# First block: head sums by transposes and VectorE, causal masks by VectorE, factor spreads moved; second block: gates in PSUM

### Which function is being tuned?

```python
def fox_mixer(q, k, v, f_logit, b_forget, q_norm, k_norm, out_norm):
    ...
    qh = rms_norm(q.astype(f32).reshape(Bsz, L, H, D), q_norm) * (D ** -0.5)
    kh = rms_norm(k.astype(f32).reshape(Bsz, L, H, D), k_norm)
    ...
    F = jnp.cumsum(log_f, axis=1)
    ...
        s = jnp.einsum('bqhd,bkhd->bhqk', qb, kh)
        s = s + (Fb.transpose(0, 2, 1)[..., None] - F_keys)
        q_pos = i * T + jnp.arange(T)
        s = jnp.where(k_pos[None, :] <= q_pos[:, None], s, -jnp.inf)
        p = jax.nn.softmax(s, axis=-1)
    ...
    return headwise_rms(o, out_norm, D).astype(dtype)
...
def ssd_mixer(...):
    ...
    return headwise_rms(y, norm_g, GROUP_W // G).astype(dtype)
...
def nsa_mixer(...):   # second block
    ...
    g = jax.nn.sigmoid(gates)
    return g[..., 0:1] * o_cmp + g[..., 1:2] * o_slc + g[..., 2:3] * o_win
```

### What does the change do?

All that follows is in the first block, except the last point. A head's squares are transposed by four 128x128 transposes in place of four matmuls by two columns, and VectorE totals the 512 columns in PSUM (tensor_reduce). Queries and keys get a bank each, and two reductions. The mask matmuls are gone, and with them three constant tiles; VectorE adds the mask in PSUM for two heads at once (128 x 512) after the scores, and ScalarE's exp of the ssd segments waits for that. The spreads of q and k move from slot 18 to 19, of ssd from 24 to 25, of fox from 26 to 27, of gla from behind slot 31 to the middle of slot 32, of sc from 32 to 34; VectorE's and ScalarE's steps on them move too. For ssd the factors are four, each over 128 channels. In the second block exp of the gates is written in place in PSUM, and VectorE's add and reciprocal read it there, for one half at a time.

```diff
-AFTER1 = {9: (("gla_z", 0),), 15: (("xsT", 3), ("qk_sums", 4)), 16: (("rowsT", 2),),
-          17: (("seg0", 0), ("seg1", 1), ("sc0", 7)), 18: (("fox_rq", 2), ("fox_rk", 3)), 19: (("seg2", 0), ("seg3", 1), ("sc1", 4)),
+AFTER1 = {9: (("gla_z", 0),), 15: (("xsT", 3), ("q_sums", 4)), 16: (("rowsT", 2), ("k_sums", 1)),
+          17: (("seg0", 0), ("seg1", 1), ("sc0", 7)), 19: (("fox_rq", 2), ("fox_rk", 3), ("seg2", 0), ("seg3", 1), ("sc1", 4)),
           21: (("ssd_y", 7),), 22: (("fox_o0", 4),), 23: (("fox_o1", 0), ("ssd_sums", 7)),
-          24: (("gla_kd", 1), ("gla_att0", 2), ("gla_att1", 3), ("ssd_r", 7)), 25: (("fox_sums", 4),), 26: (("fox_r", 4),),
-          27: (("gla_kv", 7),), 29: (("gla_o", 1),), 30: (("gla_sums", 2),), 31: (("gla_r", 2), ("sc_sums", 3)), 32: (("sc_r", 3),)}
+          24: (("gla_kd", 1), ("gla_att0", 2), ("gla_att1", 3)), 25: (("ssd_r", 7), ("fox_sums", 4)),
+          27: (("fox_r", 4), ("gla_kv", 7)), 29: (("gla_o", 1),), 30: (("gla_sums", 2),), 31: (("sc_sums", 3),), 32: (("gla_r", 2),), 34: (("sc_r", 3),)}
...
-            def mask_scores(out, mask):
-
-                ends = bass.AP(out.tensor, out.offset, [out.ap[0], (2 * P, 2), (1, P)])
-                pe.matmul(ends, identR[:], mask.unsqueeze(1).to_broadcast([P, 2, P]), start=True, stop=False, skip_group_check=True)
...
-                def sums(out, squares, at, groups):
-
+                def sums(name, squares):
+
+                    out = claim(pe, L, name)
                     for T in range(NT):
                         for t in range(2):
-                            c = at + T * 4 + t * 2
-                            mm = pe.matmul(out[:, c:c + 2], squares[:, t * SEQ + T * P:t * SEQ + (T + 1) * P], groups, start=(T == 0 and t == 0 and at == 0),
-                                           stop=True, skip_group_check=True)
-                    return mm
+                            c = T * SEQ + t * P
+                            mm = pe.transpose(out[:, c:c + P], squares[:, t * SEQ + T * P:t * SEQ + (T + 1) * P], ident)
+                    full(L, name, mm)
...
+                def spread_midway(c):
+
+                    return (lambda: branch_spread("gla")) if c == 32 else None
...
+            def add_mask(mask):
+
+                ends = twin[0][:].rearrange("p (h b n) -> p h b n", h=2, b=4)[:, :, 0:3:2, :]
+                return dve.tensor_tensor(ends, ends, bc(mask.unsqueeze(1).unsqueeze(1), [P, 2, 2, P]), ALU.add)
...
                     for e in range(2):
                         wait_full(dve, L, ("s", t, e))
+                    own.link(add_mask(c_("negq")))
                     S = two(twin[0][:])
...
+                def segments_masked(heads):
+
+                    for h in heads:
+                        wait_full(dve, L, f"seg{h}")
+                    add_mask(c_("negT")).then_inc(ev("segments_masked"), 1)
...
+                def summed_squares(name, sums, n):
+
+                    wait_full(dve, L, name)
+                    return dve.tensor_reduce(sums, psum(L, name)[:].rearrange("p (g n) -> p g n", g=n), AX, ALU.add)
+
                 def factors(b):
 
+                    n = 4 if b == "ssd" else 8
...
+                    own.link(summed_squares(name, sums[:, 0:n], n))
...
                     if c == 32:
                         wait_drained(dve, L, "gla_o")
                         scaled("gla")
-                        factors("sc")
                     if c == 33:
                         lower("gla", yhi[:, 2:4, :], ylo[:, 2:4, :])
+                        factors("sc")
+                    if c == 35:
                         wait_drained(dve, L, ("ip", DB))
                         scaled("sc")
-                    if c == 34:
                         lower("sc", thi[:, 0:2, :], tlo[:, 0:2, :])
...
-                        nc.scalar.activation(m2("gate", 64)[:, T * 32:T * 32 + 24], out[:, GW:GATED], ACT.Exp, scale=-1.0).then_inc(ev("gates_exp"), 1)
-                        drained(L, ("ip", m), nc.scalar.copy(m2("vsw", 512)[:, T * GW:(T + 1) * GW], out[:, 0:GW]))
+                        nc.scalar.copy(m2("vsw", 512)[:, T * GW:(T + 1) * GW], out[:, 0:GW])
+                        nc.scalar.activation(out[:, GW:GATED], out[:, GW:GATED], ACT.Exp, scale=-1.0).then_inc(ev("gates_exp"), 1)
```

More of the change, by code:

```diff
@@ L309, in build @@
         con = sb("con", [P, CON_W])
-        identR = sb("identR", [P, P], F32R)
-        maskR = sb("maskR", [P, P], F32R)
-        maskT = sb("maskT", [P, P], F32R)
         hhi = sb("hhi", [P, 2 * NCT * 2 * NCMP], F32R)
@@ L830, in spread, with early_tile @@
                 return mm
-            def early_tile(L, c, n, out):
+            def early_tile(L, c, n, out, midway=None):
                 if c in (2, 3):
@@ L836, in early_tile @@
                 else:
-                    fm_tile(L, n, out, ready=(lambda j: wait_drained(pe, L, ("norm", 1, j))) if c == 4 else None)
+                    fm_tile(L, n, out, ready=(lambda j: wait_drained(pe, L, ("norm", 1, j))) if c == 4 else None, midway=midway)
             def first_mixer(L):
@@ L850, in chunk @@
                     else:
-                        early_tile(L, c, n, out[:, c % 2 * SEQ:(c % 2 + 1) * SEQ])
+                        early_tile(L, c, n, out[:, c % 2 * SEQ:(c % 2 + 1) * SEQ], midway=spread_midway(c))
                 def gate_logits():
@@ L891, in segments @@
                     wait_drained(pe, L, "rows_scratch")
-                    for h in heads:
-                        mask_scores(out[h], maskT[:])
                     DL, DR = m1("DL", SEQ), m1("DR", SEQ)
@@ L896, in segments @@
                         rows = slice(32 * h, 32 * h + 4)
-                        pe.matmul(out[h][:, 0:SEQ], DL[rows, 0:P], DR[rows, :], start=False, stop=False, skip_group_check=True)
+                        pe.matmul(out[h][:, 0:SEQ], DL[rows, 0:P], DR[rows, :], start=True, stop=False, skip_group_check=True)
                     for h in heads:
@@ L935, in pair_scores @@
                     wait_drained(pe, L, "fox_rk")
-                    pe.wait_ge(ev("mask_ready"), L.each)
                     FL, FR = m1("FL", SEQ), m1("FR", SEQ)
-                    for e in range(2):
-                        mask_scores(out[e], maskR[:])
                     for T, cols in ((0, slice(0, P)), (1, slice(P, 3 * P))):
@@ L942, in pair_scores @@
                             rows = half_rows(e)
-                            pe.matmul(out[e][:, cols], fT[rows, 0, t, T * P:(T + 1) * P], fT[rows, 1, t, 0:(T + 1) * P], start=False, stop=False, skip_group_check=True)
+                            pe.matmul(out[e][:, cols], fT[rows, 0, t, T * P:(T + 1) * P], fT[rows, 1, t, 0:(T + 1) * P], start=(T == 0), stop=False, skip_group_check=True)
                     for T, cols in ((0, slice(0, P)), (1, slice(P, 3 * P))):
@@ L961, in branch_sums @@
                 def branch_sums(b):
-                    out = claim(pe, L, f"{b}_sums")
                     pe.wait_ge(ev(f"{b}_squares"), L.l * (2 if b == "fox" else 1) + (2 if b == "fox" else 1))
                     c = (b in ("fox", "sc")) * 512
-                    full(L, f"{b}_sums", sums(out, m1("sq", 1024)[:, c:c + 512], 0, ones[:, 0:2] if b == "ssd" else c_("half")))
+                    sums(f"{b}_sums", m1("sq", 1024)[:, c:c + 512])
                 def branch_spread(b):
@@ L972, in branch_spread, with keys_and_queries_spread @@
                     full(L, f"{b}_r", spread(out, factors_of(b)))
+                def keys_and_queries_spread():
+                    for i, name in enumerate(("fox_rq", "fox_rk")):
+                        out = claim(pe, L, name)
+                        wait_drained(pe, L, "q_sums")
+                        full(L, name, spread(out, factors_of("qk")[:, i * 512:(i + 1) * 512]))
+                def spread_midway(c):
+                    return (lambda: branch_spread("gla")) if c == 32 else None
                 def keys_turned():
@@ L1040, in first_mixer @@
                         turn_probs(L, TURNED1[c], m1("P", 1536)[:, TURNED1[c] * 768:(TURNED1[c] + 1) * 768])
-                    if c == 27:
-                        gla_states_wait()
                     if c < CHUNKS1:
@@ L1050, in first_mixer @@
                                 wait_drained(pe, L, f"{BRANCHES[i]}_r")
-                            acc_slot(L, FFN_SLOTS + slot1(c), sources[i][:, t, :], rests[i][:, t, :], wo, c == CHUNKS1)
+                            acc_slot(L, FFN_SLOTS + slot1(c), sources[i][:, t, :], rests[i][:, t, :], wo, c == CHUNKS1, midway=spread_midway(c))
                         elif c == STAGES1 - 2:
@@ L1058, in first_mixer @@
                         inputs_turned()
-                        out = claim(pe, L, "qk_sums")
                         pe.wait_ge(ev("qk_squares"), L.l * 2 + 1)
-                        sums(out, m1("fsq", 1024)[:, 0:512], 0, c_("half"))
+                        sums("q_sums", m1("fsq", 1024)[:, 0:512])
                     if c == 16:
@@ L1064, in first_mixer @@
```

(60 more changed lines are left out.)

### Where does the old version spend its time?

One profiled execution on the slowest core, in us unless ns is written; L12 is line 12 of the kernel. 1 busy time (PEld: TensorE's weight loads), 2 busy tenths in 40 slices (PEclk: granted clock), 3 DMA queues, 4 the chain that ended last, 5 costly groups with the idle time before them and its releaser, 6 DMA issues.

```text
span 2059.0 us, 35031 instructions
## 1 busy us (share of the span) xinstructions
PE 2031.1 (99%) x12172; PEld 1755.1 (85%) x12172; DVE 805.0 (39%) x1776; ACT 1082.1 (53%) x1879; POOL 1575.6 (77%) x672
## 2 busy tenths in 40 slices
PE   8999999999999999999999999999999999999998
PEld 7888988888888898888888888888888888878887
DVE  3223744222422374422242237632223224763223
ACT  5445545444555554544455457654455445755444
POOL 6888756888888875688888886378887887546886
PEclk9999999999999999999999999999999999999999
DMA  7555534555555553455555554455555555444553
GB/s 251 191 187 184 185 114 130 188 191 186 179 187 192 178 185 113 133 191 186 191 177 188 189 188 135 159 177 188 190 188 180 186 191 177 145 177 156 189 192 125
DMA packets 100977, 362.29 MB, mean 176 GB/s; under 512 B 11808, under 2 KB 13088, under 8 KB 100768
## 3 DMA queue, kind: packets, MB, share of 16 engines
q1 hardware_dynamic: 100320, 359.78, 52.5%
q10 hardware_dynamic: 576, 1.41, 0.2%
HBM read 360.10 MB, written 1.05 MB: 175 GB/s over the span
## 4 chain that ended last, share of the span: by engine, by line
PE 94%; DVE 3%; ACT 1%; DMA 1%; issue 1%; SPq 0%; POOLq 0%; DVEq 0%; POOL 0%; ACTq 0%
PE twin L623 30%; PE twin L629 19%; PE twin L697 9%; PE twin L699 9%; PE twin L698 9%; PE twin L625 4%; PE twin L626 4%; PE twin L813 1%; DMA raw<-in_w_dram 1%; PE twin L670 1%; PE twin L756 1%; PE twin L671 1%; PE twin L672 1%; PE twin L819 1%; DVE early L1702 1%
## 5 line engine op out<-in xcount | busy, mean ns | idle before, releaser
L581 POOL TENSOR_TENSOR wlo<-raw,whi 128x1024 fp32r<-128x1024 f32 (+1 forms) x663 | 1573.7, 2403 | 472.7 <-ACT whi L1313 472.5
L1313 ACT CAST whi<-raw 128x1024 fp32r<-128x1024 f32 x664 | 677.1, 1050 | 75.6 <-PE twin L629 35.9
L1762 DVE TENSOR_TENSOR twin<-twin,mix 128x512 f32<-128x512 f32 x168 | 117.6, 700 | 752.8 <-ACT mix L1372 752.1
L623 PE MATMUL twin<-turned,whi 128*128 128x512 f32 x1344 | 370.0, 396 | 2.4 <-DVE turned L1702 2.1
L623 PE MATMUL twin<-early,whi 128*128 128x512 f32 x1344 | 369.9, 396 | 0.7
L1372 ACT COPY mix<-twin 128x512 f32<-128x512 f32 x168 | 98.6, 587 | 434.6 <-PE twin L629 434.6
L629 PEld LDWEIGHTS twin<-turned,wlo 128*128 128x128 f32 x1936 | 288.1, 190 | 28.9
L629 PE MATMUL twin<-turned,wlo 128*128 128x256 f32 x1936 | 309.2, 282 | 0.0
L699 PE MATMUL twin<-wlo,hhi 128*128 128x512 f32 x720 | 283.7, 394 | 0.0
L697 PE MATMUL twin<-whi,hhi 128*128 128x512 f32 x720 | 283.3, 393 | 0.0
L698 PE MATMUL twin<-whi,hlo 128*128 128x512 f32 x720 | 282.2, 392 | 0.0
(11 more groups left out here) (289 smaller groups left out, 2064.7 us busy)
## 6 DMA issues: line engine op xcount, KB each, us to landing
raw<-in_w_dram SPq DMA_DIRECT2D x680, 512.0 KB, 3.3
con<-in_con_dram ACTq DMA_DIRECT2D x1, 1113.5 KB, 8.5
x<-in_x_dram SPq DMA_DIRECT2D x2, 256.0 KB, 3.8
x<-in_x_dram SPq DMA_DIRECT2D x1, 512.0 KB, 6.0
mix<-in_last_gain_dram SPq DMA_DIRECT2D x1, 512.0 KB, 4.2
out_dram<-xs SPq DMA_DIRECT2D x1, 512.0 KB, 2.6
par<-in_par_dram SPq DMA_DIRECT2D x2, 208.0 KB, 3.3
out_dram<-xs SPq DMA_DIRECT2D x1, 320.0 KB, 2.7
```

The costliest lines, as they stand in the source:

```text
L581: nc.gpsimd.tensor_tensor(wlo[:, place, cols], raw[:, place, cols], whi[:, place, cols].bitcast(F32), ALU.subtract).then_inc(split_done, 1)
L623: pe.matmul(out, hi, both.rearrange("p c n -> p (c n)"), start=start and k == 0, stop=False, skip_group_check=True)
L1313: nc.scalar.copy(whi[:, place, cols], raw[:, place, cols]).then_inc(hi_done, 1)
L1762: dve.tensor_tensor(both, both, kept[:, s], ALU.add).then_inc(summed, 1)
```

### How fast was the old version?

| what | before |
|---|---|
| median of three executions | 2061.31 us |
| profiled execution, its own time | 2060.95 us |
| its span | 2059.0 us |
| TensorE matmul busy | 2031.1 us (99%), granted clock 1.0 throughout |
| TensorE weight load busy | 1755.1 us (85%) |
| VectorE busy | 805.0 us (39%) |
| ScalarE busy | 1082.1 us (53%) |
| GpSimd busy | 1575.6 us (77%) |
| DMA | mean 176 GB/s, queue busy 52.5% |
| chain that ended last | PE 94%, VectorE 3%, ScalarE 1%, DMA 1%, issue 1% |
| VectorE add of 128x512 in PSUM (L1768) | 0.700 us each |
| VectorE normalisation of q and k after their spread (L1917), one layer | 1.41 us for two |

### Faster or slower?

Run time went down by 0.64%.

The changed kernel takes 2047.72 us (median of four, 2046.8 to 2048.37) against 2060.44 us (median of four, 2059.41 to 2062.02) for the kernel before on the same chip: ratio 0.9936, 95% interval 0.9924 to 0.9949, 12.7 us less. The profiled executions have spans of 2045.0 and 2059.0 us, 14.0 us apart.

What follows compares the result with a forecast made beforehand. TensorE, 99% busy, was taken to bound the kernel where the change acts. Sums 4.7, masks 2 and spread waits 3 us made about 10 us; less 0.5 us given back, the forecast was 2051.5 us, range 2047.5 to 2056.5.

Steps and rivals of the forecast that it cites:

- The direction: Whole kernel: faster, by 0.5%; chances 0.88 faster by over 0.2%, 0.09 within 0.2%, 0.03 slower by over 0.2%.
- the main mechanism: Where the change acts, TensorE bounds the kernel, so what leaves its order leaves the time; about 10 us before losses.
- the gates in PSUM of the second block are off TensorE's path and change nothing: Second block: putting the gates in PSUM was claimed to leave TensorE's path and the time unchanged.
- The sums: First block, six per layer in two layers: transposes replacing two-column matmuls save 0.4 us each, 4.7 us in all.
- The masks: First block: removing eight pairs of mask matmuls from TensorE, at 0.25 us of pitch each, saves 2 us.
- VectorE's adds fitted: First block's pairs: VectorE's added 0.7 us ahead of each pair's maxima should fit in 1.5 us of room.
- The waits at the spreads: First block: later spreads remove TensorE's waits for VectorE's factors, 3.2 us in all; 3 us was credited.
- What is given back: First block, sc factors spread at slot 34, needed at 36: some tenths of a microsecond waited; 0.5 us taken off.

### Why was the prediction right in its direction, and which step failed?

The forecast was 2051.5 us, 9.8 us less than 2061.31, with a range of 2047.5 to 2056.5; the change brought 12.7 us, and 2047.72 us lies 0.2 us inside the low end. The direction and the main mechanism held; one step was wrong and several terms were too small.

**The main cause.** TensorE was busy 99% of the span before, and most of what left its order, and most of what it waited for, left the time. The first block's two mixers took 135.29 us each before and 129.84 and 129.88 us after, 10.9 of the 14.0 us between the two spans. The larger part is the sums together with the places of the spreads (the transposes that lay a head's factors back out, for which TensorE waits until VectorE is done): with both put back the kernel took 2055.98 us, 8.3 us more than the 2047.72 us of the changed kernel. The masks are 2.5 us (with them alone put back it took 2050.22 us). The third part is the gates in the second block, 1.9 us by the traces.

**The step that failed: "the gates in PSUM of the second block are off TensorE's path and change nothing".** They are on it. With the gates alone put back in SBUF the kernel took 2050.62 us, 2.9 us more; 1.9 us of it is the gates, as TensorE reaches the transposes of the scaled probabilities 31.12 us into the mixer with them in SBUF and 30.2 us with them in PSUM, and the rest lies in a later stretch that varies between runs, so that it can't be given to the gates. The prediction gave no reason for putting this at nothing. The trace of before held two rows against it: TensorE waited 3.6 us in all for ScalarE's scaled probabilities, and VectorE's add over 128x48 in SBUF took 1.40 us, ending within 0.05 us of GpSimd's subtraction. On PSUM the add takes 0.19 us for one half of the columns while GpSimd works, the factors that VectorE makes next are earlier, and the wait fell to 0.7 us. A new wait of 0.26 us a layer stands against it: VectorE's reciprocal now frees the bank of the projection, where ScalarE's copy did before. The Trainium skill, "SBUF — State Buffer", section "Who interferes with whom", describes such a meeting: VectorE and GpSimd share a pair of SBUF ports as an exclusive lock, taken by a VectorE tensor_scalar in a two-port mode, or by a VectorE instruction with two SBUF inputs against a GpSimd instruction that reads SBUF, and whoever comes second waits for the whole instruction. The trace agrees, with 1.40 us against 0.19 us for the add, and with 2.69 us against 0.96 us for a product of two SBUF operands; that the small add ran in a two-port mode no run here shows.

**The sums, forecast at 4.7 us.** A sum of squares over a head took TensorE 0.81 us as matmuls by two columns. The forecast took the cost of the four transposes that replace them from a spread, 0.42 us; as sums they take 0.35 us, so a sum saves 0.46 us and not 0.4, 5.5 us for twelve. With the sums alone back the kernel took 2053.55 us, 5.8 us more. The forecast treated this as worth the same wherever the spreads stand. It isn't: with the spreads at their old slots a mixer takes 134.1 us with transposes and 134.0 us with the two-column sums.

**The masks, forecast at 2 us.** Measured 2.5 us. The distance between starts that was assumed for a pair of mask matmuls, 0.25 us, is 0.33 us at the places where nothing else changed (1.86 to 1.53 us for a pair of segments and their scores). VectorE's adds fitted, as was said: no wait appeared at the pairs' transposes or at the scores of q and k.

**The waits at the spreads, forecast at 3 us.** All of them went. Counted by the distances between starts, they cost more than the 3.2 us of idle time that the profile of before gives them: 1.20 us a layer around the fox spread and 1.08 us around those of gla and sc, 4.6 us in two layers. And their worth is conditional: with the spreads alone put back the kernel took 2057.35 us, 9.6 us more. VectorE's reduction (0.69 us for 512 columns) makes the factors later and TensorE arrives sooner, and its waits there were 8.9 us; with the two-column sums put back as well they were 3.2 us.

**What is given back, forecast at 0.5 us at the factors of the sc mixer.** The profile names no wait there. It came in another place and was larger: 0.77 us a layer ahead of the first slot of output weights (from the start of gla's output matmuls 3.15 against 2.38 us), since VectorE's product of the gla states now falls together with a GpSimd subtraction. With the states read from PSUM the product took 0.96 us and that stretch 2.39 us, although VectorE's order was kept, so it was the meeting with GpSimd and not the order. The time didn't improve with it (2047.82 us): the first block's mixers became 1.2 us shorter in all, and the second block's, where the weights came no sooner, 1.0 us longer.

**What kept the time inside the range.** Partly luck. The gains were put too low by about 5 us together (sums 0.8, masks 0.5, waits 1.6, gates 1.9) and the loss too low by 1.0 us, so that the second miss covers a part of the first.

**What is not the change.** About 1.1 us of the 14.0 us between the two spans is in feed-forward stretches and the start, in code that is equal; a feed-forward stretch takes one of two values in such code (below).

### What carries over to other kernels?

Where one engine's order is the path, price what leaves it by the distance between starts, and then ask whether the next hand-over is far enough behind: a shorter piece of work ahead of a hand-over that already waits is worth nothing until the hand-over is moved too. Look at small VectorE operations on SBUF that take much longer than others of their size, and compare their ends with the ends of GpSimd's instructions; here moving such an operand of 48 columns to PSUM was worth 0.9 us a layer. A change that shifts VectorE against GpSimd by a microsecond makes new meetings of this kind, and they are worth a search in the trace of after. And a gain on the path ahead of a point where the weights arrive late is lost there: look at what the engine that takes the weights waits for.

### What did the runs show of the hardware that was not expected?

A VectorE add over 128x48 floats in SBUF took 1.40 us and a product over 768 columns with both operands in SBUF 2.69 us (0.96 us alone), each ending with or 0.8 us after GpSimd's running instruction; with the operand in PSUM they took 0.19 us (for half the columns) and 0.96 us at a time when GpSimd was busy. GpSimd is held too: its subtraction took 2.89 us in place of 2.40.

Transfers of equal size, a weight slot of 512 KB at the same place of the kernel, took 3.5 us in one run and 4.1 us in another, and TensorE's work behind them moved with it: a stretch of the second block's mixer took 20.35 to 21.24 us over the eight kernels.

The second feed-forward of a layer, equal code in all eight kernels, took either about 181.6 or about 182.2 us between the same marks (184.5 or 185.1 us for the last one, to the end). Its loop turned in 8.347 or in 8.380 us throughout; the first feed-forward's loop turned in 8.367 us in every case looked at. Which value came up did not follow any edit: 182.2, 182.2, 181.6 before, 181.6 three times after, 182.2, 181.6, 182.2 with the gates back. The second block's mixers with the gates in PSUM varied from 127.5 to 128.4 us, all of it in the stretch behind the weights named above. Differences of one profile pair below about 1 us are therefore not to be given to a change, and why the loop takes these two values isn't settled by these runs.
